# Hybrid decoder block on eight cores: the down projection once over all of K, as seven half products per block, instead of four times over a part of K

## The chip, the cores and the metric

The kernel runs on all 8 cores of one Trainium2 chip. Two cores share a batch entry, and each of them computes half of its 2048 rows (eight tiles of 128 rows), without talking to the other. The metric is the device time of the slowest core in microseconds, as the median of several runs.

## The reference, cut to what matters

One layer: RMSNorm, a combined input projection, sparse attention beside a gated spatial unit, a merge and an output projection with a residual add; then a SwiGLU feed-forward network. Only the last is touched:

```python
D_MODEL = 2048;  SEQ = 2048;  BATCH = 4
D_FF = 5632                                   # 44 chunks of 128
...
        x = x + merged @ w_out[l]
        h = _rmsnorm(x, norm2_g[l])
        x = x + (jax.nn.silu(h @ w_ffn_gate[l]) * (h @ w_ffn_up[l])) @ w_ffn_down[l]
```

## The kernel before

**Order.** A planner (`Order`, `plan_rest`, `plan_ffn`) writes one list of steps. Each engine's program goes through this list and issues, in its order, the steps that belong to it, with waits on semaphores whose counts the planner worked out. So the order of VectorE's work (DVE in the rows), of TensorE's (PE), and of the two DMA queues is fixed in advance: `weight_queue` on GpSimd (POOL) loads weight blocks into slots, `row_queue` on SP loads and stores everything else.

**Feed-forward network.** D_FF is cut into 22 pairs of 256 columns (f2), of which each has a gate and an up weight block (j = 0, 1). Pair 0 is computed plainly. Pairs 1 to 21 are computed by a Winograd form of Strassen's scheme: rows (512 and 512), columns (128 and 128) and K (1024 and 1024) are halved, and seven products P1 to P7 of half size (8 matmuls of 512 columns, in f16) take the place of eight. The sums of weights (`wsum`) and the sums of products (`gu`) are made by VectorE. The result a = silu(gate) * up goes to `aT`, in bf16, with 1024 rows in its free dimension.

**Down projection.** `aT` has room for 12 chunks. So the pairs are done in four passes (`PASSES = [6, 6, 6, 4]`), and after each the down projection runs over the K of that pass: for each of four blocks of 512 columns (dblk) and each weight block of up to 8 chunks, eight row tiles (tt), each with its own bank of PSUM, take 8 (or 4) matmuls of 512 columns at L1368. After the last weight block of a pass and dblk, VectorE adds the bank to the residual rows `x1` in SBUF (L2008), which stand there as f32 from the output projection to the end. In the last pass SP stores each such piece to `y_own` (L2131).

**Slots.** From the FFN on, weight blocks go round four slots of SBUF; the load of a block waits until the block four before it has been used. The loads convert f32 in DRAM to 16 bits in SBUF.

Of the kernel before, what the change touches and what calls it, by code (L numbers as in the profile page):

```python
# [35 lines left out]
PASSES = [6, 6, 6, 4]  # L36
# [753 lines left out]
def plan_rest(o, bl):  # L790
# [57 lines left out]
    def n2(tt):  # L848
        o.add('xnorm', 16 + tt, o.cnt['o'])
# [5 lines left out]
    for tt in range(8):  # L855
# [6 lines left out]
        d.add(0, lambda tt=tt: n2(tt))  # L862
    d.add(0, lambda: (o.add('xscale', 23), o.at.update(o_done=o.n)))

    f2s = [range(sum(PASSES[:i]), sum(PASSES[:i + 1])) for i in range(4)]
# [31 lines left out]
    plan_ffn(o, f2s, gu, dn)  # L897
# [5 lines left out]
def plan_ffn(o, f2s, gu, dn):  # L903
# [4 lines left out]
    def wsum(f2, j, what):  # L908
        o.add('wsum', f2, j, what)

    def after(f2, prod, j, nxt):
# [13 lines left out]
        elif prod == 'P2':  # L925
            out('silu11' if j == 0 else 'a11')
        elif prod == 'P7':
# [31 lines left out]
    for fp in range(4):  # L959
        for f2 in f2s[fp]:  # L960
            if f2 == 0:
                continue
            nxt = f2 + 1 if f2 + 1 in f2s[fp] else None
            bank = {}
            if f2 == f2s[fp][0]:
                o.turn = 0
            for prod in SLOTS:
                for j in range(2):
                    blk = gu[f2][j]
# [11 lines left out]
                    o.at['prod', f2, j, prod] = u.n  # L981
# [6 lines left out]
                    elif prod == 'P3':  # L988
                        o.bank_open[b] = ('c12', m + 1)
# [1269 lines left out]
```

## Time and profile before

| what | us |
|---|---|
| median of 3 runs | 2021.98 |
| lowest, highest | 2020.68, 2397.2 |
| the profiled execution | 2021.66 |
| its span (slowest core, core 1) | 2019.9 |
| spans of the eight cores | 2006.4 to 2019.9 |
| PE busy, of the span | 1964.5 (97%) |
| DVE busy, of the span | 1006.2 (50%) |
| mean granted clock of core 1 | 0.993 |

The profiled execution stands 0.3 us below the median. The span runs from the first to the last instruction of the slowest core, and the time of the execution is 1.8 us longer. The half products of gate and up (L1355, 508.5 us) and the down projection (L1368, 304.5 us) keep TensorE busy for 813 us at the end of it. Busy time of a matmul ends with a modelled end, so neighbouring matmuls overlap in it: where 512 columns are streamed back to back, the record of one is 0.379 us long and the next starts 0.216 us later.

### The profile page before, as it was taken

The page shows a single profiled execution, that of the slowest core. Times are in us where ns is not written, and L with a number is a line of the kernel's source. Part 1 is how long each engine was busy: PE and PEld are TensorE (multiplying, and loading weights), DVE is VectorE, ACT ScalarE, POOL GpSimd, SP SyncE. Part 2 cuts the span into 40 slices and gives each one's busy share as a digit, 9 for nine tenths or more (in the row PEclk, how much of TensorE's full clock was granted, in tenths as well). Part 3 has the DMA queues.
Part 4 walks back from the last instruction along what each step waited for, and adds up shares of the span by engine and source line. Part 5 has one row for each costly group of instructions (what it writes and reads, how often), then busy time and mean ns, then how long its engine had stood idle before and what let it go on. Part 6 is the DMA issues. An engine that isn't in the chain of part 4 may idle for free.

```text
span 2019.9 us, 32570 instructions; the slowest of 8 cores (2006.4 to 2019.9 us)
## 1 busy us (share of the span) xinstructions
PE 1964.5 (97%) x11766; PEld 1033.4 (51%) x11766; DVE 1006.2 (50%) x1779; ACT 635.5 (31%) x1127; POOL 132.9 (7%) x254
## 2 busy tenths in 40 slices
PE   4999999999999999999999999999999999999999
PEld 3895443334444555764458854444444444444444
DVE  2532212687888876016642465533554345533653
ACT  2643563879776654240000421100111001100110
POOL 0010001110000000000000000000000000000000
PEclk8999999999999999999999999999999999999999
DMA  8551237553443455842998444345443444435444
GB/s 212 174 115 25 42 92 130 111 109 71 104 116 95 113 126 139 207 86 49 245 225 212 80 84 84 73 76 101 80 89 63 85 91 93 77 70 101 80 88 174
DMA packets 77787, 221.61 MB, mean 110 GB/s; under 512 B 15232, under 2 KB 17920, under 8 KB 73280
## 3 DMA queue, kind: packets, MB, share of 16 engines
q0 software_dynamic: 36000, 137.37, 38.3%
q1 hardware_dynamic: 41632, 82.16, 12.3%
q8 instruction: 99, 1.62, 0.3%
q14 instruction: 56, 0.46, 0.1%
HBM read 328.27 MB, written 29.88 MB: 177 GB/s over the span
## 4 chain that ended last, share of the span: by engine, by line
PE 91%; DMA 4%; ACT 2%; DVE 1%; issue 1%; POOL 0%; ACTq 0%; DVEq 0%; POOLq 0%; SPq 0%
PE ps L1333 42%; PE ps L1355 25%; PE ps L1368 15%; PE ps L1419 2%; DMA arena<-w_in 2%; PE ps L1464 2%; PE ps L1450 2%; PE ps L1431 1%; PE ps L1391 1%; DMA arena<-w_out 1%; DVE arena L1687 1%; PE ps L1376 1%; ACT arena L1505 1%; DMA arena<-x_perm 1%; DMA arena<-escr 0%
## 5 line engine op out<-in xcount | busy, mean ns | idle before, releaser
L1333 PE MATMUL ps<-arena 128*128 128x512 bf16 (+3 forms) x5568 | 991.4, 333 | 11.7 <-DMA arena<-w_in 5.4
L1333 PEld LDWEIGHTS ps<-arena 128*128 128x128 bf16 (+2 forms) x5568 | 533.3, 99 | 371.1 <-issue 45.1
L1355 PE MATMUL ps<-arena 128*128 128x512 f16 x2352 | 508.5, 379 | 1.2 <-DVE arena L1952 1.2
L1355 PEld LDWEIGHTS ps<-arena 128*128 128x128 f16 x2352 | 230.1, 98 | 278.9 <-issue 1.6
L1368 PE MATMUL ps<-arena 128*128 128x512 bf16 x1408 | 304.5, 379 | 1.8 <-DVE arena L2001 1.8
L1368 PEld LDWEIGHTS ps<-arena 128*128 128x128 bf16 x1408 | 137.7, 98 | 168.2 <-issue 2.3
L2008 DVE TENSOR_TENSOR arena<-arena,ps 128x512 f32<-128x512 f32 x128 | 87.3, 688 | 212.2 <-PE ps L1368 212.2
L1792 DVE TENSOR_SCALAR_CACHE_REDUCE arena<-arena 128x2048 bf16<-128x2048 f32 (+6 forms) x112 | 172.7, 1542 | 5.2
L1567 ACT ACTIVATE arena<-ps,arena 128x512 bf16<-128x512 f32 (+1 forms) x272 | 160.1, 663 | 31.7 <-PE ps L1419 30.2
L1664 ACT ACTIVATE arena<-arena 128x512 f32<-128x512 f32 x63 | 39.8, 632 | 272.6 <-DVE arena L1978 150.6
L1651 ACT ACTIVATE arena<-ps 128x512 f32<-128x512 f32 x42 | 25.1, 599 | 316.0 <-PE ps L1355 316.0
L1587 ACT ACTIVATE arena<-ps,arena 128x512 bf16<-128x512 f32 (+1 forms) x160 | 96.5, 659 | 45.4 <-PE ps L1450 44.0
L2036 POOL DMA_DIRECT2D arena<-w_in x96 | 51.3, 541 | 813.8 <-PE ps L1333 735.1
L1731 DVE SCALAR_TENSOR_TENSOR arena<-ps,arena 128x512 bf16<-128x512 f32 (+1 forms) x52 | 39.0, 750 | 113.7 <-ACT arena L1548 113.6
L1687 DVE SCALAR_TENSOR_TENSOR arena<-arena 128x2048 bf16<-128x2048 f32 (+1 forms) x24 | 56.3, 2348 | 33.0 <-DMA arena<-c_g1b 11.5
L1505 ACT ACTIVATE arena<-arena 128x1536 bf16<-128x1536 f32 x8 | 11.9, 1486 | 189.1 <-DVE arena L1907 188.5
L1907 DVE SCALAR_TENSOR_TENSOR arena<-ps,arena 128x256 f32<-128x256 f32 x64 | 26.5, 423 | 70.8 <-PE ps L1333 64.4
L1969 DVE TENSOR_TENSOR arena<-arena,ps 128x512 f32<-128x512 f32 x42 | 28.9, 688 | 56.1 <-PE ps L1355 56.0
L1391 PE MATMUL ps<-arena 128*128 128x128 bf16 (+1 forms) x384 | 27.9, 230 | 28.4 <-DVE arena L1687 28.4
L1829 DVE TENSOR_TENSOR arena<-arena 128x512 bf16<-128x512 bf16 (+2 forms) x128 | 43.9, 360 | 23.3 <-ACT arena L1587 18.0
L1419 PE MATMUL ps<-arena 64*128 64x512 bf16 (+1 forms) x304 | 53.2, 374 | 2.3 <-ACT arena L1612 1.1
L1464 PE MATMUL ps<-arena 128*128 128x129 bf16 x576 | 51.1, 220 | 4.3 <-DVE arena L1829 3.8
(133 smaller groups left out, 1281.7 us busy)
## 6 DMA issues: line engine op xcount, KB each, us to landing
arena<-w_in POOLq DMA_DIRECT2D x96, 512.0 KB, 8.0
arena<-w_gate POOLq DMA_DIRECT2D x44, 512.0 KB, 6.7
arena<-w_up POOLq DMA_DIRECT2D x44, 512.0 KB, 8.8
arena<-x_perm SPq DMA_DIRECT2D x16, 1024.0 KB, 7.0
gscr<-arena SPq DMA_DIRECT2D x64, 256.0 KB, 2.9
arena<-gscr SPq DMA_DIRECT2D x64, 256.0 KB, 7.3
arena<-w_down POOLq DMA_DIRECT2D x16, 1024.0 KB, 7.5
arena<-x_perm SPq DMA_DIRECT2D x32, 256.0 KB, 16.0
```

The source lines that it names most:

```text
L1333: ins = e.matmul(out, lhs(c), rhs(c), start=(c == 0), stop=(c == u.mms - 1))
L1355: ins = e.matmul(psb[u.bank], lhs[:, c, :], rhs[:, c, :], start=(first and c == 0), stop=(c == 7), skip_group_check=not first)
L1368: ins = e.matmul(psb[tt], aT[:, f0 + c, tt * 128:(tt + 1) * 128], slot[:, c, :], start=(f0 + c == 0), stop=(last and c == nf - 1))
L1391: ins = e.transpose(pv[:, c * 128:(c + 1) * 128], xn[:, c0:c0 + 128], ident if m < 16 else ident16)
L1419: ins = e.matmul(psb[w.bank[i]][:, 0:wc], qiT[k // 4][64 * a:64 * a + 64, 8 * (k % 4) + g, :], kiT2[64 * a:64 * a + 64, c0:c0 + wc], start ...
L1464: ins = e.matmul(psb[w.bank][:, hh * 130:hh * 130 + 129], PT[w.n % 3][:, (j - g0) * 128:(j - g0 + 1) * 128], V[:, j, h, 0:129], start=(j = ...
L1567: e.activation(out=Rt[slots[i]][:, 0:wc], in_=psb[w.bank[i]][:, 0:wc], func=AF.Relu, scale=absw[:, x:x + 1]).then_inc(SEM['relu_a'])
L1587: e.activation(out=PT[w.n % 3][:, 0:wg], in_=psb[w.bank][:, 0:wg], func=AF.Exp, scale=SCALE, bias=csm[:, 4 + h:5 + h]).then_inc(SEM['ex'])
L1687: e.scalar_tensor_tensor(out=xn, in0=xb, scalar=sc[:, 2:3], in1=GB, op0=ALU.mult, op1=ALU.mult).then_inc(SEM['n_xn'])
L1792: link(e.tensor_scalar(out=hits[:, 0:Sk], in0=acc[k % 2][:, 0:Sk], scalar1=cMid, scalar2=None, op0=ALU.is_ge, op1=ALU.add, accum_out=cCnt))
L2008: e.tensor_tensor(out=x, in0=x, in1=psb[tt], op=ALU.add).then_inc(SEM['down'])
L2036: e.dma_start(out=ring[:, c0 * b.ncols:(c0 + n) * b.ncols], in_=weights[b.w][b.tile, :, r0 * b.ncols:(r0 + n) * b.ncols]).then_inc(SEM['w% ...
```

## The change

All 22 pairs are computed first. `aT` now holds all 44 chunks (`aT_lo`, `aT_hi`, in f16); the room comes from `x1`, whose finished rows are stored to a scratch tensor `xscr` in DRAM (`x1_store`) and read back piece by piece (`xin`).

The down projection then runs once. The output is cut in halves of rows (tiles 0 to 3, tiles 4 to 7) and each block of 256 columns (8 blocks, dblk) in halves of 128 columns; K is halved within each pair of chunks. Seven products P1 to P7, now of 128 columns, take the place of eight. For each of four quadrants qd (row tile qd with row tile qd + 4) seven sums stay open in PSUM, 28 in all, over three parts of K (8, 7 and 7 pairs of chunks, kb = 0, 1, 2). P1, P6, P2, P7 of a quadrant are in one bank, P5, P4, P3 in the next.

New work on VectorE: `asub` (once per pair, in place), `asum` (three operations per pair of chunks, into SBUF that the last pair of gate and up leaves), `dsum` (four weight sums for each of 24 weight blocks, numbered 1 to 4, the third in place in the slot), and `dout` (seven operations that bring the seven sums of a quadrant into four pieces of 128 columns of residual in a buffer `ob`, of which there are three). SP loads the residual into `ob` in two DMAs of 128 KB and stores the result in two.

```diff
-PASSES = [6, 6, 6, 4]
+NPAIR = 22
+KPARTS = [(0, 8), (8, 7), (15, 7)]
...
-        d.add(0, lambda tt=tt: n2(tt))
+        d.add(0, lambda tt=tt: (n2(tt), o.add('x1_store', tt, o.cnt['o'])))
...
-    for fp in range(4):
-        for f2 in f2s[fp]:
-            gu[f2] = (o.block('w_gate', f2, 256), o.block('w_up', f2, 256))
-        nch = 2 * PASSES[fp]
-        for dblk in range(4):
-            for f0 in range(0, nch, 8):
-                nf = min(8, nch - f0)
-                dn[fp, dblk, f0] = o.block('w_down', dblk, 512, row0=(2 * f2s[fp][0] + f0) * 128, K=nf)
-                o.todo[dn[fp, dblk, f0]] = 8
+    for f2 in range(NPAIR):
+        gu[f2] = (o.block('w_gate', f2, 256), o.block('w_up', f2, 256))
+    for dblk in range(8):
+        for kb, (l0, nl) in enumerate(KPARTS):
+            dn[dblk, kb] = o.block('w_down', dblk, 256, row0=256 * l0, K=2 * nl)
+            o.todo[dn[dblk, kb]] = 28
...
+DSLOTS = ['P1', 'P2', 'P7', 'P6', 'P5', 'P3', 'P4']
...
+            if j == 1:
+                o.add('asub', f2 - 1)
...
+            if nxt is None:
+                asums({'P1': 0, 'P6': 2, 'P2': 5, 'P7': 8, 'P5': 9, 'P4': 10, 'P3': 10}[prod])
+                if prod in ('P7', 'P5'):
+                    for what in ((1, 2) if prod == 'P7' else (3, 4)):
+                        o.add('dsum', 0, 0, what)
+    o.add('asub', NPAIR - 1)
+    for i in range(3):
+        o.add('xin', i)
+    for dblk in range(8):
+        for kb, (l0, nl) in enumerate(KPARTS):
+            blk = dn[dblk, kb]
+            for qd in range(4):
+                i = 4 * dblk + qd
+                for prod in DSLOTS:
                     o.use(blk)
-                    m = 2 * (f2 - 1) + j
-                    acc = {'P2': 'P1', 'P7': 'P6', 'P4': 'P6', 'P3': 'P5'}.get(prod)
-                    if acc is None:
-                        b = bank[prod, j] = o.take()
-                        free = o.bank_open[b]
-                    else:
-                        b = bank[acc, j]
-                        free = ({'P2': 'p1', 'P7': 'u2', 'P4': 'u3', 'P3': 'c22'}[prod], m + 1)
-                    u = Unit('prod', o.n, b, free, blk, (f2, j, prod), 0, m, 8)
+                    free = ('', 0)
+                    if kb == 0 and prod == 'P1':
+                        if dblk:
...
+                            free = ('dout', 7 * (i - 3))
...
+                if kb == 2:
+                    o.add('dout', i)
+                    if i and i + 2 < 32:
+                        o.add('xin', i + 2)
+                after_kb = (dblk, kb + 1) if kb < 2 else (dblk + 1, 0)
+                if after_kb[0] < 8:
+                    o.add('dsum', *after_kb, qd + 1)
+                if dblk == 0 and kb < 2:
+                    asums(min(NPAIR, 10 + 2 * (4 * kb + qd + 1)))
...
+        def down_product(dblk, kb, qd, prod, i):
+
+            l = KPARTS[kb][0] + i
+            w11, w12, w21, w22, t = wd_parts(dblk, kb)
+            t0 = slice(qd * 128, qd * 128 + 128)
+            t1 = slice(512 + qd * 128, 512 + qd * 128 + 128)
+            return {'P1': (a_chunk(2 * l)[:, t0], w11[:, i]), 'P2': (a_chunk(2 * l + 1)[:, t0], w21[:, i]),
+                    'P3': (asum[3 * l + 2][:, t0], w22[:, i]), 'P4': (a_chunk(2 * l + 1)[:, t1], t[4][:, i]),
+                    'P5': (asum[3 * l + 1][:, t0], t[1][:, i]), 'P6': (asum[3 * l][:, t0], t[2][:, i]),
+                    'P7': (a_chunk(2 * l)[:, t1], w12[:, i])}[prod]
...
+                    if prod == 'P7':
+                        q.wait_ge(H['asub'], l0 + nl)
+                        q.wait_ge(H['dt3'], n + 1)
+                    elif prod == 'P6':
+                        q.wait_ge(H['as'], 3 * (l0 + nl - 1) + 1)
+                        q.wait_ge(H['dt2'], n + 1)
+                    elif prod == 'P5':
+                        q.wait_ge(H['as'], 3 * (l0 + nl - 1) + 2)
+                        q.wait_ge(H['dt1'], n + 1)
+                    elif prod == 'P3':
+                        q.wait_ge(H['as'], 3 * (l0 + nl - 1) + 3)
+                    elif prod == 'P4':
+                        q.wait_ge(H['dt4'], n + 1)
+                    for i in range(nl):
+                        lhs, rhs = down_product(dblk, kb, qd, prod, i)
+                        ins = e.matmul(down_bank(qd, prod), lhs, rhs, start=(kb == 0 and i == 0 and prod in ('P1', 'P5')),
+                                       stop=(kb == 2 and i == nl - 1), skip_group_check=True)
...
+                elif kind == 'dsum':
+                    dblk, kb, what = p
+                    n = 3 * dblk + kb
+                    blk = down_blk[dblk, kb]
+                    w11, w12, w21, w22, t = wd_parts(dblk, kb)
+                    q.wait_ge(H['w%d' % o.slot_of[blk]], o.landed[blk])
+                    old = ((n - 2) // 3, (n - 2) % 3, 3)
+                    if what == 1:
...
+                        e.tensor_tensor(out=t[1], in0=w12, in1=w11, op=ALU.subtract).then_inc(SEM['dt1'])
+                    elif what == 2:
...
+                        e.tensor_tensor(out=t[2], in0=w22, in1=t[1], op=ALU.subtract).then_inc(SEM['dt2'])
+                    elif what == 3:
+                        q.wait_ge(H['dt1'], n + 1)
+                        e.tensor_tensor(out=w12, in0=w22, in1=w12, op=ALU.subtract).then_inc(SEM['dt3'])
...
+                        e.tensor_tensor(out=t[4], in0=w21, in1=t[2], op=ALU.subtract).then_inc(SEM['dt4'])
+                elif kind == 'dout':
+                    i = p[0]
+                    qd, y = i % 4, ob[i % 3]
+                    q.wait_ge(H['mm'], o.at['dprod', i // 4, 2, qd, DSLOTS[-1]] + 1)
+                    q.wait_ge(H['ob%d' % (i % 3)], 64 * (i // 3) + 32)
+                    e.tensor_tensor(out=y, in0=y, in1=down_bank(qd, 'P1').unsqueeze(1).broadcast_to([128, 4, 128]),
+                                    op=ALU.add).then_inc(SEM['dout'])
+                    q.wait_ge(H['dout'], 7 * i + 1)
+                    e.tensor_tensor(out=y[:, 1:4], in0=y[:, 1:4],
+                                    in1=down_bank(qd, 'P6').unsqueeze(1).broadcast_to([128, 3, 128]),
+                                    op=ALU.add).then_inc(SEM['dout'])
+                    e.tensor_tensor(out=y[:, 0], in0=y[:, 0], in1=down_bank(qd, 'P2'), op=ALU.add).then_inc(SEM['dout'])
+                    q.wait_ge(H['dout'], 7 * i + 2)
+                    e.tensor_tensor(out=y[:, 2:4], in0=y[:, 2:4],
+                                    in1=down_bank(qd, 'P7').unsqueeze(1).broadcast_to([128, 2, 128]),
+                                    op=ALU.add).then_inc(SEM['dout'])
+                    q.wait_ge(H['dout'], 7 * i + 4)
+                    y2 = y.rearrange("p (r c) n -> p c r n", r=2)[:, 1]
+                    e.tensor_tensor(out=y2, in0=y2, in1=down_bank(qd, 'P5').unsqueeze(1).broadcast_to([128, 2, 128]),
+                                    op=ALU.add).then_inc(SEM['dout'])
+                    e.tensor_tensor(out=y[:, 2], in0=y[:, 2], in1=down_bank(qd, 'P4'), op=ALU.add).then_inc(SEM['dout'])
+                    q.wait_ge(H['dout'], 7 * i + 5)
+                    e.tensor_tensor(out=y[:, 1], in0=y[:, 1], in1=down_bank(qd, 'P3'), op=ALU.add).then_inc(SEM['dout'])
...
+                elif kind == 'x1_store':
+                    tt, done = p
+                    q.wait_ge(H['o'], done)
+                    e.dma_start(out=Xscr[tt * 128:(tt + 1) * 128, :], in_=x1[tt]).then_inc(SEM['xst'], 16)
...
+                elif kind == 'xin':
+                    i = p[0]
+                    c0 = 256 * (i // 4)
+                    q.wait_ge(H['xst'], 128)
+                    if i < 3:
+                        q.wait_ge(H['amul'], 4 * (NPAIR - 1))
+                    q.wait_ge(H['ob%d' % (i % 3)], 64 * (i // 3))
+                    for row in range(2):
+                        r0 = 128 * (i % 4 + 4 * row)
+                        e.dma_start(out=ob[i % 3][:, 2 * row:2 * row + 2, :],
+                                    in_=Xscr[r0:r0 + 128, c0:c0 + 256].rearrange("p (c n) -> p c n", c=2)).then_inc(
+                                        SEM['ob%d' % (i % 3)], 16)
+                elif kind == 'dout':
+                    i = p[0]
+                    c0 = 256 * (i // 4)
+                    q.wait_ge(H['dout'], 7 * i + 7)
+                    for row in range(2):
+                        r0 = 128 * (i % 4 + 4 * row)
+                        e.dma_start(out=y_own[r0:r0 + 128, c0:c0 + 256].rearrange("p (c n) -> p c n", c=2),
+                                    in_=ob[i % 3][:, 2 * row:2 * row + 2, :]).then_inc(SEM['ob%d' % (i % 3)], 16)
+            for i in range(3):
+                q.wait_ge(H['ob%d' % i], 64 * (11 if i < 2 else 10))
 
```

**TensorE, inside the down projection, before**: from one block of 512 columns to the next. `s_down` counts VectorE's adds, `s_w` a weight slot's loads.

```order
L1368 MATMUL ps<-arena 128x512 [waits s_w1]
L1368 MATMUL ps<-arena 128x512 x31
L1368 MATMUL ps<-arena 128x512 [waits s_down,s_w2]
L1368 MATMUL ps<-arena 128x512 x7
L1368 MATMUL ps<-arena 128x512 [waits s_down]
```

**TensorE, the same place in the changed kernel**: the end of column block 0 and quadrant 0 of block 1. `s_dt1` to `s_dt4` count VectorE's four weight sums, `s_dout` its output operations.

```order
L1447 MATMUL ps<-arena 128x128 x153
L1447 MATMUL ps<-arena 128x128 [waits s_dout,s_w1]
L1447 MATMUL ps<-arena 128x128 x15
L1447 MATMUL ps<-arena 128x128 [waits s_dt3]
L1447 MATMUL ps<-arena 128x128 x7
L1447 MATMUL ps<-arena 128x128 [waits s_dt2]
L1447 MATMUL ps<-arena 128x128 x7
L1447 MATMUL ps<-arena 128x128 [waits s_dt1]
L1447 MATMUL ps<-arena 128x128 x15
L1447 MATMUL ps<-arena 128x128 [waits s_dt4]
L1447 MATMUL ps<-arena 128x128 x7
L1447 MATMUL ps<-arena 128x128 [waits s_dout]
```

Where TensorE waited for a bank and a weight block only, P7, P6, P5 and P4 of the first quadrant now each wait for a weight sum.

**VectorE, at the end of a pass, before**: the last products of a pair, the adds of the down projection, and the weight sums of the next pass.

```order
L2001 TENSOR_TENSOR arena<-arena 128x512 [waits s_silu,s_c12]
L2008 TENSOR_TENSOR arena<-arena,ps 128x512 [waits s_mm] x28
L1947 TENSOR_TENSOR arena<-arena 128x1024 [waits s_w2]
L1952 TENSOR_TENSOR arena<-arena 128x1024 [waits s_s1]
L1947 TENSOR_TENSOR arena<-arena 128x1024 [waits s_w5]
```

**VectorE, between two column blocks, in the changed kernel**: the last operation of quadrant 2's output, weight sum 3 (L2039), the seven operations of quadrant 3's output, weight sum 4 (L2044), and the first sums for the part of K after that (L2031, L2036). `s_ob` counts the loads and stores of a residual buffer.

```order
L2067 TENSOR_TENSOR arena<-arena,ps 128x128 [waits s_dout]
L2039 TENSOR_TENSOR arena<-arena 128x8x128
L2050 TENSOR_TENSOR arena<-arena,ps 128x512 [waits s_mm,s_ob0]
L2053 TENSOR_TENSOR arena<-arena,ps 128x384 [waits s_dout]
L2056 TENSOR_TENSOR arena<-arena,ps 128x128
L2058 TENSOR_TENSOR arena<-arena,ps 128x256 [waits s_dout]
L2063 TENSOR_TENSOR arena<-arena,ps 128x2x128 [waits s_dout]
L2065 TENSOR_TENSOR arena<-arena,ps 128x128
L2067 TENSOR_TENSOR arena<-arena,ps 128x128 [waits s_dout]
L2044 TENSOR_TENSOR arena<-arena 128x1024 [waits s_dt2]
L2031 TENSOR_TENSOR arena<-arena 128x896 [waits s_w2]
L2036 TENSOR_TENSOR arena<-arena 128x896 [waits s_dt1]
```

One add per tile has become seven operations per quadrant, and the weight sums that the next block needs stand between and behind them.

**SP, from the output projection to the second output, in the changed kernel**: before, 32 stores to `y_own` stood alone behind the last row here.

```order
L2273 DMA arena<-x_perm 128x512 x16
L2279 DMA xscr<-arena 128x2048 [waits s_o] x8
L2289 DMA arena<-xscr 128x256 [waits s_xst,s_amul]
L2289 DMA arena<-xscr 128x256 x5
L2298 DMA y_own<-arena 128x256 [waits s_dout]
L2298 DMA y_own<-arena 128x256
L2298 DMA y_own<-arena 128x256 [waits s_dout]
L2298 DMA y_own<-arena 128x256
L2289 DMA arena<-xscr 128x256 [waits s_ob0]
L2289 DMA arena<-xscr 128x256
```

The stores of x1 are behind all loads of x1, and each later residual load is behind the two stores of an output.

## Rows read from the trace of the kernel before

**Rows 1.** The page: busy time by engine, and TensorE's clock in 40 slices.

```profile
PE 1964.5 (97%) x11766; PEld 1033.4 (51%) x11766; DVE 1006.2 (50%) x1779; ACT 635.5 (31%) x1127; POOL 132.9 (7%) x254
...
PEclk8999999999999999999999999999999999999999
```

**Rows 2.** The page: the chain that ended last, by engine.

```profile
PE 91%; DMA 4%; ACT 2%; DVE 1%; issue 1%; POOL 0%; ACTq 0%; DVEq 0%; POOLq 0%; SPq 0%
```

**Rows 3.** The page: groups of instructions, busy us, mean ns, idle before.

```profile
L1368 PE MATMUL ps<-arena 128*128 128x512 bf16 x1408 | 304.5, 379 | 1.8 <-DVE arena L2001 1.8
...
L2008 DVE TENSOR_TENSOR arena<-arena,ps 128x512 f32<-128x512 f32 x128 | 87.3, 688 | 212.2 <-PE ps L1368 212.2
```

**Rows 4.** Waits from 1190 us to the end: total us, times, longest.

```profile
PE ps L1368 <- DVE arena L2001: 1.8, 1, 1.8
```

**Rows 5.** Timeline of TensorE at the transposes (start, us), and their weight loads by form.

```profile
1145.27 1.05 PE L1391 MATMUL ps<-arena 128*128 128x128 f16 x16 [1.01 <-DVE arena L1687]
1146.15 3.66 PE L1333 MATMUL ps<-arena 128*128 128x256 bf16 x32
...
L1391 PEld LDWEIGHTS ps<-arena 128*128 128x128 f16 x128 | 7.5, 97 | 4.2 <-issue 3.6
```

**Rows 6.** VectorE's groups by form, up to 1190 us: busy us, mean ns.

```profile
L1829 DVE TENSOR_TENSOR arena<-arena 128x512 bf16<-128x512 bf16 x72 | 29.5, 422 | 11.6 <-ACT arena L1587 8.8 <-DVE arena L1795 2.2 <-DVE arena L1817 0.2
...
L1844 DVE TENSOR_TENSOR arena<-ps,arena 128x384 bf16<-128x384 f32 x16 | 8.9, 558 | 1.7
...
L1856 DVE TENSOR_TENSOR arena<-arena 128x128 bf16<-128x128 f32 x8 | 1.7, 286 | 30.0 <-DMA arena<-c_tril 30.0
```

**Rows 7.** Timeline of VectorE: weight sums (L1952 waits for L1947), and behind a11.

```profile
1403.91 0.68 DVE L1947 TENSOR_TENSOR arena<-arena 128x1024 f16<-128x1024 f16 x1
1404.70 0.69 DVE L1952 TENSOR_TENSOR arena<-arena 128x1024 f16<-128x1024 f16 x1
1405.31 0.69 DVE L1947 TENSOR_TENSOR arena<-arena 128x1024 f16<-128x1024 f16 x1
...
1418.85 0.69 DVE L1973 TENSOR_TENSOR arena<-arena,ps 128x512 f32<-128x512 f32 x1 [0.97 <-PE ps L1355]
```

**Rows 8.** The chain that ended last, in order of time, from 1940 us.

```profile
1960.85 0.14 issue
1960.99 55.43 PE ps L1368 x256
...
2016.51 0.69 DVE arena L2008
```

**Rows 9.** DMA issues (KB each, median us to landing), and one issue on SP.

```profile
arena<-gscr SPq DMA_DIRECT2D x64, 256.0 KB, 7.3
...
y_own<-arena SPq DMA_DIRECT2D x32, 256.0 KB, 2.5
...
1963.74 0.34 SPq L2131 DMA_DIRECT2D y_own<-arena  x1
```

**Rows 10.** Busy time by stretch: engines, granted clock, DMA share, GB/s.

```profile
1205.00:1960.00 755.00, 753.03 (x3489) 341.24 (x3488) 365.06 (x557) 76.90 (x125) 54.61 (x104) 1.00 0.44 83
```

**Rows 11.** TensorE behind waits, and the stretch after each; the last three are core 2.

```profile
608.70 0.39 PE L1464 MATMUL ps<-arena 128*128 128x129 bf16 x4 [3.83 <-DVE arena L1829]
609.20:612.60 3.40, 3.40 (x10) 0.74 (x8) 2.66 (x6) 1.27 (x2) 0.00 (x0) 0.50 0.03 7
...
755.25 1.89 PE L1333 MATMUL ps<-arena 128*128 128x512 bf16 x8 [1.86 <-ACT arena L1619]
755.00:758.40 3.40, 3.15 (x27) 1.99 (x28) 2.21 (x9) 1.27 (x4) 0.00 (x0) 1.00 0.97 164
...
335.35 0.71 PE L1419 MATMUL ps<-arena 64*128 64x512 bf16 x4 [1.05 <-ACT arena L1612]
337.59 1.87 PE L1333 MATMUL ps<-arena 128*128 128x512 bf16 x4 [1.53 <-DMA arena<-w_in]
337.00:340.40 3.40, 2.81 (x8) 0.74 (x9) 0.65 (x2) 0.51 (x2) 0.00 (x0) 0.54 0.96 169
```

More of the change, by code:

```diff
@@ new lines, in plan_ffn @@
+    for f2 in range(1, NPAIR):
+        nxt = f2 + 1 if f2 + 1 < NPAIR else None
+        bank = {}
+        for prod in SLOTS:
+            for j in range(2):
+                blk = gu[f2][j]
+                o.use(blk)
+                m = 2 * (f2 - 1) + j
+                acc = {'P2': 'P1', 'P7': 'P6', 'P4': 'P6', 'P3': 'P5'}.get(prod)
+                if acc is None:
+                    b = bank[prod, j] = o.take()
+                    free = o.bank_open[b]
+                else:
+                    b = bank[acc, j]
+                    free = ({'P2': 'p1', 'P7': 'u2', 'P4': 'u3', 'P3': 'c22'}[prod], m + 1)
+                u = Unit('prod', o.n, b, free, blk, (f2, j, prod), 0, m, 8)
+                o.n += 1
+                o.at['prod', f2, j, prod] = u.n
+                o.at['prod_bank', f2, j, prod] = b
+                o.add('prod', u=u)
+                if prod == 'P2':
+                    o.bank_open[b] = ('silu', 4 * (f2 - 1) + 1) if j == 0 else ('amul', 4 * (f2 - 1) + 1)
+                elif prod == 'P4':
+                    o.bank_open[b] = ('c21', m + 1)
+                elif prod == 'P3':
+                    o.bank_open[b] = ('c12', m + 1)
+                after(f2, prod, j, nxt)
+                o.used(blk, u.n)
+            if nxt is None:
[3 more added lines that the diff above has]
+                        o.add('dsum', 0, 0, what)
@@ L1059, in build @@
     W = o.steps
-    ffn_first = {f2: sum(PASSES[:i]) for i in range(4) for f2 in range(sum(PASSES[:i]), sum(PASSES[:i + 1]))}
+    down_blk = {(b.tile, kb): i for i, b in enumerate(o.blocks) if b.w == 'w_down'
+                for kb, (l0, nl) in enumerate(KPARTS) if b.row0 == 256 * l0}
     ffn_blk = {(f2, j): i for i, b in enumerate(o.blocks) for j, w in enumerate(('w_gate', 'w_up'))
@@ L1075, in build @@
     w_up = din("w_up", [22, 128, 16 * 256])
-    w_down = din("w_down", [4, 128, 44 * 512])
+    w_down = din("w_down", [8, 128, 44 * 256])
     c_bf = din("c_bf", [128, 592])
@@ L1358, in tensor_engine @@
                     ins.then_inc(SEM['mm'])
-                elif kind == 'down':
-                    fp, dblk, f0, nf, tt, last = u.p
-                    if u.free[1]:
-                        q.wait_ge(H[u.free[0]], u.free[1])
-                    q.wait_ge(H['w%d' % o.slot_of[u.blk]], o.landed[u.blk])
-                    q.wait_ge(H['u'], 4)
-                    q.wait_ge(H['amul'], 4 * (sum(PASSES[:fp]) + (f0 + nf) // 2 - 1))
-                    slot = WIDE[o.slot_of[u.blk]]
-                    for c in range(nf):
-                        ins = e.matmul(psb[tt], aT[:, f0 + c, tt * 128:(tt + 1) * 128], slot[:, c, :],
-                                       start=(f0 + c == 0), stop=(last and c == nf - 1))
+                elif kind == 'dprod':
+                    dblk, kb, qd, prod = u.p
+                    l0, nl = KPARTS[kb]
+                    n = 3 * dblk + kb
+                    if prod == 'P1':
+                        for sem, count in ([u.free] if u.free[0] in ('', 'dout') else u.free):
+                            if count:
+                                q.wait_ge(H[sem], count)
+                        q.wait_ge(H['w%d' % o.slot_of[u.blk]], o.landed[u.blk])
+                        q.wait_ge(H['u'], 4)
+                    if prod in ('P1', 'P2', 'P4'):
+                        q.wait_ge(H['amul'], 4 * (l0 + nl - 1))
+                    if prod == 'P7':
[7 more added lines that the diff above has]
+                        q.wait_ge(H['dt1'], n + 1)
+                    elif prod == 'P3':
+                        q.wait_ge(H['as'], 3 * (l0 + nl - 1) + 3)
+                    elif prod == 'P4':
+                        q.wait_ge(H['dt4'], n + 1)
[3 more added lines that the diff above has]
+                                       stop=(kb == 2 and i == nl - 1), skip_group_check=True)
```

143 lines of the change are left out of this document (81 added, 62 removed).

## Prediction

> **What bounds the kernel now.** I read the page from the top. TensorE is busy 97% of the span at a granted clock of 2.4 GHz [rows 1], and the chain that ended last is 91% TensorE [rows 2]. The forecast is therefore a count of matmul time plus a list of the places where TensorE would stand still. The down projection is L1368: 1408 matmuls of 512 columns, 304.5 us, 0.216 us apart; VectorE adds each of its 128 finished tiles in one operation of 0.69 us, under other matmuls [rows 3]. Its whole idle time on TensorE is one wait of 1.8 us where the last pair of gate and up hands over [rows 4]. So the three hand-overs that the change removes cost nothing today, and the gate and up products keep their count and time.
>
> **Matmuls: what is removed and added.** Seven half products do 7/8 of the columns: 22 pairs of K tiles x 7 products x 4 quadrants x 8 column blocks = 4928 matmuls of 128 columns. Today 1408 x 0.2159 = 304.0 us. The price of a 128-column matmul with weights of its own is read from the transposes: 16 in a row take 1.05 us from the first start to the last end and the next matmul starts 0.88 us after the first (1146.15 against 1145.27) [rows 5], that is 0.055 to 0.056 us each. With 0.0558, 4928 x 0.0558 = 275.0 us. **Saved: 29.0 us**, 1.4% of the time, and this is all that the change can win. The row is a run of 16 and the new stage has hundreds in a row; from above the bound is the duration of one weight load, 0.098 us [rows 5]. I take 0.0558, since inside those 16 a weight load that could not keep up would have shown after the second.
> The Trainium skill speaks against the change here: "TensorE: Matmul & The Clock Gate", section "Back-to-back issue gap", gives about 81 ns per matmul for a sustained stream of weight load and matmul at 128 columns. An estimate by that figure is 399 us for the stage, 95 us more than today. The row above disagrees at 55 to 56 ns, over 16 matmuls.
>
> **VectorE: two prices.** An independent f16 sum of 1024 elements takes 0.685 us and the next starts 0.61 us after it; a dependent one starts 0.79 us after it (1403.91, 1404.70, 1405.31) [rows 7]. So an operation costs its duration less 0.08 where the next is independent, plus 0.10 where the next waits for it. Durations by width: f32 512: 0.69; 384: 0.56; 128: 0.286, so 256: 0.42; f16 128x512 two-byte operands: 0.42 [rows 3, 6].
> One 'dout' (the seven sums of a quadrant) is 512 wide and waited for (0.79), 384 (0.47), 128 (0.20), 256 and waited for (0.53), 256 (0.34), 128 (0.20), 128 (0.29): **2.82 us** instead of 0.69 us for a tile. 32 of them make 90 us, the 96 weight sums some 53 us, over 275 us: VectorE is not the bound on average. It is at the seam between two column blocks.
>
> **The seam, step by step.** Let 0 be the end of the last matmul of quadrant 0 in the third K part. A quadrant lasts 49 x 0.0558 = 2.73 us there, 56 x 0.0558 = 3.12 us in the first part, one product of it 0.446 us. VectorE starts 0.25 us after the matmul stream ends (0.09 after the modelled end, 2016.42 to 2016.51 [rows 8], and that end lies 0.16 behind the stream). Its order is fixed: dout, sum 1, dout, sum 2, dout, sum 3, dout, sum 4 of the next block's weights.
> VectorE: dout 0.25 to 3.07; sum 1; dout 3.59 to 6.41; sum 2; dout 6.93 to 9.75; sum 3 ends 10.36; dout 10.27 to 13.09; sum 4 ends 13.70.
> TensorE: quadrant 3 ends at 8.19, P1 and P2 of the next block run to 9.08. P7 needs sum 3: it starts at 10.46, **1.4 us late**. P7, P6, P5, P3 end at 12.25. P4 needs sum 4: with the 0.14 us of issue [rows 8] it starts at 13.84, **another 1.6 us late**. Without waits it would start at 8.19 + 6 x 0.446 = 10.87. Loss 2.97 us, at 7 seams 20.8 us. Behind sum 4 VectorE has 12 us free for the next block's sums, so parts two and three meet no wait, and the banks that P1 of each quadrant waits for have long been added.
> Into this goes the residual. Only two of the four loads of a seam are there beforehand. The third is issued behind dout one: two stores, two loads at 0.34 us an issue [rows 9], so at 3.07 + 0.1 + 1.36 = 4.53, and is wanted at 6.93; the fourth has the same 2.4 us. A 256 KB store lands in 2.5 us with the queues otherwise empty; gate rows of 256 KB, loaded in bursts, needed 7.3 us [rows 9]. Here weights take 0.44 of the DMA engines [rows 10]. I take 3.3 us, nearer the first, since only 512 KB are in flight: 0.9 us more per seam (both have the same slack, so the delay comes once). From below 0, from above 4.9. **Stalls: 3.9 x 7 = 27 us**, bounds 21 and 55.
>
> **The clock.** Each seam has 4 us of idle time within 6 us. On core 1 a wait of 3.83 us was followed by 3.4 us at 0.50, 1.2 GHz; a wait of 1.86 us alone left it at 1.00; on core 2 waits of 1.05 and 1.53 us with 0.7 us of work between were followed by 0.54 in the next 3.4 us [rows 11]. The seams look like the last. 3.4 us at half clock costs at most 1.7 us, less where it falls into the second wait. I take 1.1 us x 7 = **8 us**, bounds 0 and 24 (twice that length at every seam).
>
> **The two ends.** In the last pair VectorE gets ten 'asum' in between (each 0.53 + 0.34 + 0.34 = 1.2 us). Counting its queue, c22 of that pair is done at about 22.2 us of the pair where P3 wants it at 20.7: 1.6 us late. The old hand-over wait of 1.8 us [rows 4] goes, since the down products begin in banks that are free. These two cancel, and I cost the transition at nothing; if the order behind it ran late too it would cost 1 to 3 us. At the end today 3.6 us lie between the last matmul's stream and the end of the span (2016.26, 2019.9) [rows 8]. Then two douts are left, the second waits for its residual: 7.27 + 3.3 = 10.6, ends 13.4, stores 0.7 and lands 2.4 later: 16.5, less 8.2 for TensorE's end: 8.3 us. **+4.7 us**, bounds +3.5 and +8.
>
> **What costs nothing.** 'asub' (0.34 us once per pair) falls into the 0.97 us that VectorE waits behind a11 (before 1418.85) [rows 7]; cover gone, 0.34 x 21 = 7 us. The eight 1 MB stores of x1 go on SP's queue behind its last load, with nothing behind them until the residual loads, and are wanted only by the first a product, over 30 us later. Weight blocks: 24 loads, three blocks (over 32 us) ahead of use.
>
> **Sum** against the profiled execution, 2021.66 us (span 2019.9 and 1.8 around it; the median of the runs is 2021.98): -29.0 + 27 + 8 + 4.7 = +10.7, **2033 us**.
>
> **Rivals.**
> 1. The forecast, gain eaten by the seams: 2014 to 2052.
> 2. Residual loads land late, and that makes it slower by over 2%. Place: the third and fourth load of each seam. For it: 7.3 us of [rows 9], and a weight load is under way beside them. Against it: those loads came in bursts of 8 or more. It decides from 6.3 us on; at 7.3 us the seam costs 7.9 us, 55 in all, a last dout 4 us later, and the clock 8 to 12: 2021.7 - 29 + 55 + 9 + 8 = 2065.
> 3. The seams cost little (VectorE's sums shorter than their rows, or started sooner): 2021.7 - 29 + 4.7 = 1997. For it: VectorE is half free on average. Against it: sum 4 stands behind four douts, and 3 us would have to go from a chain of 13.7.
> 4. Weight loads are not hidden at 128 columns: 4928 x 0.098 = 483 us instead of 304, 2200 us. For it: one weight load per 128 columns is all that this stage does. Against it: [rows 5]. The Trainium skill's page "TensorE: Matmul & The Clock Gate" (section as above) would, by estimate, put it at about 2140.
>
> **How the numbers follow.** Forecast 0.75, late loads 0.12, small seams 0.08, bare weight loads 0.04, the rest 0.01. The likeliest gives 2033. The range, 2014 to 2066, goes from the seams' lower bound with no clock loss (2021.7 - 29 + 20.8 + 3.5 = 2017, some 3 us less for the durations) up to rival 2. Two per cent is about what a measurement of this kernel can tell from no change, 1981.5 and 2062.4. Faster by more asks for 40 us where 29 are the whole gain: 0.02. Slower by more: half of the late loads, the bare weight loads, a little of the forecast's tail: 0.12. Within: 0.86.
>
> **What would show it.** Matmuls of the down stage 0.056 us apart, 275 us in all; two waits of TensorE at each of 7 seams, released by VectorE's third and fourth weight sum, together 3 to 5 us; some of these followed by 1.2 GHz; VectorE's third or fourth dout waiting for the load from xscr by about a microsecond; 8 us between TensorE's end and the span's. Wrong would be: 0.08 us and more per matmul, waits of TensorE on weight loads or on 'asum' in the first block, or a gate and up stage longer than before.

## The result, and the profile after

The changed kernel takes **2080.2 us** against 2022.0 us before: the ratio is 1.0278, with a 95% interval of 1.0263 to 1.0292. 2033 us was forecast, with a range of 2014 to 2066; the measured time lies outside it, on the slow side. Some executions of most versions are longer, with a lower granted clock on the cores of one die; all medians, ratios and intervals here leave them out.

The page of the changed kernel, its busy times and its costliest groups (columns as in [rows 1, 3]; L1447 is the down projection, L1416 gate and up):

```profile
PE 1947.7 (94%) x15194; PEld 1189.3 (57%) x15286; DVE 1086.8 (52%) x2059; ACT 634.5 (31%) x1127; POOL 143.9 (7%) x274
...
PEclk9999999999999999999999999999999999889889
...
L1416 PE MATMUL ps<-arena 128*128 128x512 f16 x2352 | 508.1, 379 | 2.8 <-DVE arena L2134 1.6
...
L1447 PE MATMUL ps<-arena 128*128 128x128 f16 x4928 | 296.8, 226 | 65.0 <-DVE arena L2039 37.0
```

Where L1368 had 1.8 us of idle time [rows 3, 4], L1447 has 65.0 us. Its waits from 1700 us on, on the slowest core (core 2), in total us, times and longest:

```profile
DVE arena L2050 <- DMA arena<-xscr: 56.5, 13, 6.7
PE ps L1447 <- DVE arena L2039: 37.0, 7, 7.8
PE ps L1447 <- DVE arena L2044: 27.3, 6, 7.0
...
PE ps L1416 <- DVE arena L2134: 1.6, 1, 1.6
```

TensorE waits seven times for weight sum 3 (L2039) and six times for weight sum 4 (L2044, once of these in the first block, 1.0 us): the two places of the seam that were forecast. But VectorE stands there too, 56.5 us for residual loads. One seam, from the timeline of all engines (start us, us):

```profile
1779.87 0.69 DVE L2050 TENSOR_TENSOR arena<-arena,ps 128x512 f32<-128x512 f32 x1 [12.22 <-PE ps L1447]
...
1782.39 0.28 DVE L2067 TENSOR_TENSOR arena<-arena,ps 128x128 f32<-128x128 f32 x1
...
1782.74 0.81 SPq L2298 DMA_DIRECT2D y_own<-arena  x2
...
1783.19 0.68 DVE L2050 TENSOR_TENSOR arena<-arena,ps 128x512 f32<-128x512 f32 x1
1783.65 1.79 SPq L2289 DMA_DIRECT2D arena<-xscr  x2
...
1788.13 0.80 SPq L2289 DMA_DIRECT2D arena<-xscr  x2
...
1788.45 1.06 POOL L2186 DMA_DIRECT2D arena<-w_down  x2 [9.88 <-PE ps L1447]
...
1790.30 0.69 DVE L2050 TENSOR_TENSOR arena<-arena,ps 128x512 f32<-128x512 f32 x1 [3.36 <-DMA arena<-xscr]
...
1793.84 3.57 PE L1447 MATMUL ps<-arena 128*128 128x128 f16 x32 [5.05 <-DVE arena L2039]
...
1796.40 0.69 DVE L2050 TENSOR_TENSOR arena<-arena,ps 128x512 f32<-128x512 f32 x1 [2.70 <-DMA arena<-xscr]
...
1799.94 3.36 PE L1447 MATMUL ps<-arena 128*128 128x128 f16 x30 [2.53 <-DVE arena L2044]
```

An output takes 2.80 us (1779.87 to 1782.67; 2.82 was worked out). The third one starts 10.4 us after the first, at 1790.30, since its residual was issued from 1783.65 to 1785.44 and was there 4.8 us after that, at 1790.21. The fourth residual goes into the buffer of the first output, so its load waits until the two stores of that output (issued from 1782.74) have landed. They landed at 1788.04; the load went out at 1788.13, next to a weight block (1788.45), and landed at 1796.31. In all seven seams of this core the fourth load goes out 0.1 us or less after that landing. The 32 matmuls from 1793.84 take 3.57 us where they would take 1.95 at full speed. The granted clock of the same core (columns as in [rows 10]):

```profile
1779.00:1793.00 14.00, 9.80 (x176) 9.62 (x173) 8.79 (x23) 0.00 (x0) 1.06 (x2) 0.95 0.84 143
1793.00:1797.00 4.00, 3.16 (x31) 3.19 (x32) 1.30 (x3) 0.00 (x0) 0.00 (x0) 0.50 1.05 202
...
1708.00:2070.00 362.00, 296.90 (x4930) 294.19 (x4927) 148.62 (x349) 1.26 (x2) 22.33 (x43) 0.90 0.54 104
```

The clock stands at 0.50 (1.2 GHz) while the 32 matmuls run, and at 0.90 on average over the down projection, where it was 1.00 [rows 10]. DMA issues in that stretch (KB each, median us to landing):

```profile
arena<-w_down POOLq DMA_DIRECT2D x29, 512.0 KB, 7.1
arena<-xscr SPq DMA_DIRECT2D x64, 128.0 KB, 5.1
y_own<-arena SPq DMA_DIRECT2D x64, 128.0 KB, 3.9
```

**The account of core 2.** The stage runs from 1708.1 to 2069.8 us, 361.7 us. From the starts of its 4928 matmuls: 4928 x 0.0559 = 275.4 us; 15 stalls, 67.8 us in all, 1.8 of them in the first block (1.0 for weight sum 4, and 0.8 at 1741.4 us in the middle of a product, where TensorE waits for no semaphore); 368 matmuls at 0.107 instead of 0.056, 18.6 us. Behind it come 9.2 us. Core 2 had a span of 2015.5 us before. 2015.5 - 28.6 (304.0 to 275.4) + 67.8 + 18.6 + 5.6 (9.2 for 3.6) = 2078.9 us, its span now; the 1.6 us wait ahead of the stage took the place of the 1.8.

### The profile page after: what moved, and what is told of

It is laid out like the page before. It is cut to its first block, busy times and chain, and to the rows that moved or that the text cites. A ratio compares the mean times of both kernels' runs of the same rounds, so it can differ in the third digit from the quotient of the medians.

```text
span 2078.9 us, 40173 instructions; the slowest of 8 cores (2030.7 to 2078.9 us)
## 1 busy us (share of the span) xinstructions
PE 1947.7 (94%) x15194; PEld 1189.3 (57%) x15286; DVE 1086.8 (52%) x2059; ACT 634.5 (31%) x1127; POOL 143.9 (7%) x274
## 4 chain that ended last, share of the span: by engine, by line
PE 81%; DMA 8%; DVE 5%; ACT 3%; issue 2%; SPq 0%; DVEq 0%; POOL 0%; ACTq 0%; POOLq 0%
PE ps L1394 40%; PE ps L1416 23%; PE ps L1447 9%; DMA arena<-xscr 3%; PE ps L1498 2%; DMA y_own<-arena 2%; DMA arena<-w_in 2%; PE ps L1543 2%; PE ps L1529 2%; PE ps L1510 1%; PE ps L1470 1%; DMA gscr<-arena 1%; DVE arena L1766 1%; DMA arena<-w_out 1%; PE ps L1455 1%
## 5 line engine op out<-in xcount | busy, mean ns | idle before, releaser
L1394 PE MATMUL ps<-arena 128*128 128x512 bf16 (+3 forms) x5478 | 974.5, 331 | 14.1 <-DMA arena<-w_in 2.6
L1416 PE MATMUL ps<-arena 128*128 128x512 f16 x2352 | 508.1, 379 | 2.8 <-DVE arena L2134 1.6
L1416 PEld LDWEIGHTS ps<-arena 128*128 128x128 f16 x2352 | 230.0, 98 | 280.8 <-issue 3.7
L1447 PE MATMUL ps<-arena 128*128 128x128 f16 x4928 | 296.8, 226 | 65.0 <-DVE arena L2039 37.0
L1447 PEld LDWEIGHTS ps<-arena 128*128 128x128 f16 x4928 | 294.3, 102 | 67.7 <-issue 67.5
L2050 DVE TENSOR_TENSOR arena<-arena,ps 128x512 f32<-128x512 f32 x32 | 22.0, 686 | 144.5 <-PE ps L1447 88.0
L2125 DVE TENSOR_TENSOR arena<-arena,ps 128x512 f32<-128x512 f32 x42 | 28.9, 688 | 58.4 <-PE ps L1416 58.2
L2186 POOL DMA_DIRECT2D arena<-w_gate x44 | 23.3, 534 | 471.0 <-PE ps L1416 405.2
```

The costliest lines, as they stand in the source:

```text
L1394: ins = e.matmul(out, lhs(c), rhs(c), start=(c == 0), stop=(c == u.mms - 1))
L1416: ins = e.matmul(psb[u.bank], lhs[:, c, :], rhs[:, c, :], start=(first and c == 0), stop=(c == 7), skip_group_check=not first)
L1447: ins = e.matmul(down_bank(qd, prod), lhs, rhs, start=(kb == 0 and i == 0 and prod in ('P1', 'P5')), stop=(kb == 2 and i == nl - 1), skip_ ...
L2186: e.dma_start(out=ring[:, c0 * b.ncols:(c0 + n) * b.ncols], in_=weights[b.w][b.tile, :, r0 * b.ncols:(r0 + n) * b.ncols]).then_inc(SEM['w% ...
```

## The experiments

What TensorE lost inside the down projection, on the slowest core of each profile (from the starts of its matmuls; "slow" are those about 0.107 us apart, "end" is from the last matmul to the end of the span). The time is the median of the executions; a version marked "one execution" has only the profiled one.

| kernel | time, us | stalls, us | slow matmuls | end, us |
|---|---|---|---|---|
| before | 2022.0 | 1.8 | | 3.6 |
| changed | 2080.2 | 67.8 | 368 | 9.2 |
| sums first | 2033.5 | 25.1 | 139 | 10.3 |
| seven buffers | 2022.1 | 24.6 | 23 | 6.1 |
| both | 2004.6 | 10.9 | 32 | 6.1 |
| both, output in two halves | 1997.9 | 5.5 | 1 | 4.9 |
| changed, few weight loads (one execution) | 2043.8 | 32.9 | 166 | 10.0 |
| changed, wide rows (one execution) | 2049.7 | 39.1 | 302 | 7.6 |
| changed, stores on ScalarE (one execution) | 2094.1 | 73.1 | 272 | 8.9 |

The kernel before was run again beside the versions with several executions, and their ratios are to that: 2024.9 us beside "sums first", "seven buffers" and "both", 2023.0 beside "both, output in two halves".

### Weight sums ahead of the outputs

```diff
+                if kb == 2 and qd == 0 and dblk < 7:
+                    for what in (1, 2, 3, 4):
+                        o.add('dsum', dblk + 1, 0, what)
                 if kb == 2:
                     o.add('dout', i)
...
-                after_kb = (dblk, kb + 1) if kb < 2 else (dblk + 1, 0)
-                if after_kb[0] < 8:
-                    o.add('dsum', *after_kb, qd + 1)
+                if kb < 2:
+                    o.add('dsum', dblk, kb + 1, qd + 1)
```

> The changed kernel (2080), with one move on VectorE's list: the four weight sums of the next column block stand in front of the first output of a seam instead of behind each of the four. Theory A (the seam is a queue on VectorE in which late residual loads hold up the weight sums that TensorE waits for): the waits on weight sums 3 and 4, 64 us on core 2, go entirely; what is left is a wait of the fourth quadrant's P1 for the fourth quadrant's output, about 2 us per seam, and one low-clock stretch at most; 2005 to 2020. Theory B (the late loads themselves cost the time, whatever stands behind them, since the banks are needed too): TensorE's waits move to the banks and stay at 40 us or more; 2050 to 2070.

Measured: 2033.5 us, ratio to the kernel before 1.0041 (1.0017 to 1.0065), outside the ranges of both theories. The waits on weight sums at the seams are gone, and 47 us with them. What is left on core 2 is four waits of 4 to 7 us, all of P1 of the fourth quadrant on the output that stood there before it, as this one from the timeline of TensorE shows (L2069 is the last operation of an output):

```profile
1837.81 3.51 PE L1449 MATMUL ps<-arena 128*128 128x128 f16 x60
1848.49 1.76 PE L1449 MATMUL ps<-arena 128*128 128x128 f16 x15 [7.17 <-DVE arena L2069]
```

The place was expected, the size (about 2 us) was not: it takes residual loads that land later than I allowed. Theory A holds for most of the loss. A part of theory B is true: once a load is late enough, the bank waits as well.

### Seven residual buffers, VectorE's order unchanged

```diff
+            if i >= self.first_ffn + 44:
+                return last[(i - self.first_ffn - 44) % 3]
...
-    for i in range(3):
+    for i in range(7):
         o.add('xin', i)
...
-                    if i and i + 2 < 32:
-                        o.add('xin', i + 2)
+                    if i and i + 6 < 32:
+                        o.add('xin', i + 6)
...
-        ob = [R(off, 2 * KB, F32, "p (c n) -> p c n", c=4) for off in (93.5, 175.5, 177.5)]
+        ob = [R(off, 2 * KB, F32, "p (c n) -> p c n", c=4) for off in (93.5, 175.5, 177.5, 199.5, 201.5, 203.5, 205.5)]
```

> The changed kernel with seven residual buffers instead of three (the down weights go round three slots instead of four, which frees the room), so that all residuals of a seam are loaded before it; VectorE's order stays as it is. Theory A: VectorE waits for no load; each seam keeps the 3.0 us of its own queue (1.4 and 1.6 us), 21 us in all, the clock costs 0 to 12 us; with an end shorter by about 3 us that is 2010 to 2028. Theory B: the same. Theory C (the stalls come from weight loads that are late or collide, not from the residual): no change or worse with three slots, 2075 or more.

Measured: 2022.1 us, ratio 0.9985 (0.9974 to 0.9997), as theory A has it. VectorE waits for no residual load any more. A seam of core 5 from the timeline of TensorE (L2041 is weight sum 3, L2046 weight sum 4), and then the whole stage by engines, clock and DMA (columns as in [rows 10]):

```profile
1789.81 5.19 PE L1449 MATMUL ps<-arena 128*128 128x128 f16 x90
1796.59 1.95 PE L1449 MATMUL ps<-arena 128*128 128x128 f16 x32 [1.59 <-DVE arena L2041]
1799.89 2.28 PE L1449 MATMUL ps<-arena 128*128 128x128 f16 x38 [1.36 <-DVE arena L2046]
```

```profile
1717.00:2018.00 301.00, 279.02 (x4924) 276.24 (x4922) 149.66 (x353) 1.26 (x2) 23.55 (x45) 0.99 0.65 130
```

The idle times here count from the modelled end of a matmul. Counted from the end of the stream, the two stalls of most seams are 1.40 and 1.52 us, 21 us in all: the 1.4 and 1.6 us of the prediction. And with these two the clock does not fall, in none of the 56 seams (seven on each of eight cores): six cores have 0 or 1 slow matmuls, and the 23 or 24 of the other two stand in the first block, behind a wait of 2.7 or 3.0 us and one of 0.9 or 0.8 us there. Weight blocks with one slot fewer cost nothing that shows. Theory C falls.

### Both

The two edits above together.

> Both edits. Theory A: no wait of TensorE at any seam, clock 1.00 throughout the down projection; 2080 less 64 of waits, 18 of clock and 3 at the end, 1995 (1990 to 2000), below the kernel before. Theory C: 2030 or more.

Measured: 2004.6 us, ratio 0.9896 (0.9867 to 0.9926), faster than the kernel before, as theory A has it, but 10 us more than it expected for the slowest core, and outside its range. No core waits at a seam; spans go from 1984.1 to 2004.5 us. Part of the difference lies in core 6 (the next slowest core has 1999.3 us), where TensorE stands still in the middle of a product, ahead of a matmul that waits for no semaphore:

```profile
1887.83 8.20 PE L1451 MATMUL ps<-arena 128*128 128x128 f16 x144
1900.20 2.04 PE L1451 MATMUL ps<-arena 128*128 128x128 f16 x23 [4.17 <-issue]
```

### The changed kernel with the later weight loads left out

```diff
-            self.slot_loads[s] += 1 if self.blocks[i].K <= 8 else 2
+            if self.first_ffn is None or i < self.first_ffn + 48:
+                self.slot_loads[s] += 1 if self.blocks[i].K <= 8 else 2
...
-            self.add('wload', i, s, after)
+            if self.first_ffn is None or i < self.first_ffn + 48:
+                self.add('wload', i, s, after)
```

> The changed kernel in which only the first four blocks of the down weights are loaded; the loads of the other twenty are left out and the blocks reuse what the slots hold. It asks why a residual load takes 5.1 us (median) and not the 3.3 us of the prediction. If it is the weight blocks under way on the same DMA engines: the median falls to 3 us or less, VectorE's wait for xscr from 56 us to under 15, the time to 2025 to 2040. If it is the load itself (1 KB rows, two stores in front of it on the same queue): it stays at 4.5 us or more, and the time above 2065.

Measured, one execution: 2043.8 us. Waits (total us, times, longest) and then landings (KB each, median us) on its slowest core; L2052 is the first operation of an output:

```profile
PE ps L1449 <- DVE arena L2041: 21.2, 7, 4.2
DVE arena L2052 <- DMA arena<-xscr: 15.9, 12, 2.9
PE ps L1449 <- DVE arena L2046: 9.4, 7, 2.9
```

```profile
arena<-xscr SPq DMA_DIRECT2D x64, 128.0 KB, 3.4
y_own<-arena SPq DMA_DIRECT2D x64, 128.0 KB, 2.2
```

A residual load takes 3.4 us here instead of 5.1, and VectorE's wait falls from 56.5 to 15.9 us. So a third of the landing time, and most of the wait, is the company of the weight blocks. But 3.4 us is not the "3 us or less" expected, the wait is not under 15 us, the time lies between the two ranges, and the stalls at the seams stay 11 us above the 21 of the seven buffers: with three buffers the residual is late without weight blocks too. The 3.3 us that the prediction took is about what a load takes with no weight block beside it.

### The changed kernel with wide scratch rows

```diff
-    Xscr = nc.dram_tensor("xscr", [1024, 2048], F32, kind="Internal").ap()
+    Xscr = nc.dram_tensor("xscr", [8, 4, 128, 2, 256], F32, kind="Internal").ap()
...
+                    e.dma_start(out=ob[i % 3].rearrange("p c n -> p (c n)"),
+                                in_=Xscr[i // 4, i % 4].rearrange("p r n -> p (r n)")).then_inc(
+                                    SEM['ob%d' % (i % 3)], 16)
```

> The changed kernel (2080), with the scratch rows laid out by column block, so that a residual piece is one load of 256 KB with 2 KB per partition instead of two of 128 KB with 1 KB; the eight stores of x1 write rows of 1 KB. If a residual load is slow because of its small rows and its second issue, it lands about 1.5 us sooner and seven seams give back 10 to 20 us: 2055 to 2070. If it is slow because of what is in flight beside it, 2072 to 2085.

Measured, one execution: 2049.7 us, a larger gain than was expected of it. But the load does not land 1.5 us sooner: one load of 256 KB lands 5.0 us after its issue, about as long as each of the two of 128 KB took (5.1 us); what is saved is the second issue and half of the rows. VectorE's wait for the residual is halved:

```profile
DVE arena L2050 <- DMA arena<-xscr: 27.1, 11, 4.5
```

### The changed kernel with the output stores on ScalarE's queue

The eight lines of `dout` that store to `y_own` move, unchanged, from SP's program to ScalarE's.

> The changed kernel with three buffers and VectorE's order as they are, but the stores of the output issued by ScalarE's queue instead of SP's. Then SP no longer waits for an output before it may issue the next residual load: the third load of a seam goes out as soon as its buffer's last store has landed, 30 us early, and only the fourth is late. If the place of the loads in the queue is what made them late, TensorE's stalls fall from 64 to 35 to 45 us and the time to 2035 to 2055. If the landing time alone is, they stay above 60 and the time above 2070.

Measured, one execution: 2094.1 us, no gain that shows. The slowest core overstates the loss: on core 6 gate and up, which the edit does not touch, took 524.7 us instead of 508.1. On cores 0 to 5 it took its usual time; their spans are 2045.7 to 2066.8 us and their stalls 43 to 62 us, where the changed kernel has 2030.7 to 2078.9 us and 37 to 69 us. Both theories are wrong by halves. The stalls at weight sum 3 are now 1.1 to 1.8 us, mostly 1.40 (1.23 from the modelled end), the bare queue: the third load comes early. The fourth has to wait until the buffer's store has landed, and it is late by as much as before and more. The worst seam, TensorE and VectorE of core 6 (L2052 is weight sum 4 here, L2058 the first operation of an output):

```profile
1939.81 3.57 PE L1447 MATMUL ps<-arena 128*128 128x128 f16 x61
1944.61 1.95 PE L1447 MATMUL ps<-arena 128*128 128x128 f16 x32 [1.23 <-DVE arena L2047]
1956.47 0.69 DVE L2058 TENSOR_TENSOR arena<-arena,ps 128x512 f32<-128x512 f32 x1 [12.01 <-DMA arena<-xscr]
1960.02 2.29 PE L1447 MATMUL ps<-arena 128*128 128x128 f16 x20 [13.46 <-DVE arena L2052]
```

So the place in the queue made the third load late, but not the fourth. At all 56 seams of the eight cores the fourth load goes out 0.1 us or less after the stores of the first output have landed, and it lands 2.9 to 13.7 us after that (median 6.9). In the seam above it went out at 1942.72 and landed at 1956.38, beside a weight block issued at 1943.04 and the residual of the next seam issued at 1944.58; without weight blocks the same pair of loads took 3.6 to 5.4 us on all cores. The limit is the round of store, landing, load and landing for one of three buffers within a seam. Why a load beside others takes 13 us in one seam and 4 in another stays open, and the comparison rests on one profile.

### Both edits, and the output in two halves

On top of "both": the first four operations of an output wait for P6, the fourth product, which completes their bank, and the last three for P4.

```diff
-                    q.wait_ge(H['mm'], o.at['dprod', i // 4, 2, qd, DSLOTS[-1]] + 1)
+                    q.wait_ge(H['mm'], o.at['dprod', i // 4, 2, qd, 'P6'] + 1)
...
+                    q.wait_ge(H['mm'], o.at['dprod', i // 4, 2, qd, 'P4'] + 1)
                     q.wait_ge(H['dout'], 7 * i + 4)
                     y2 = y.rearrange("p (r c) n -> p c r n", r=2)[:, 1]
```

> The kernel with both edits (sums first, seven buffers; 2004.6), and the first four output operations of a quadrant wait only for its first four products, which fill one bank, instead of for all seven. The chain behind the last matmul falls from 2.8 to about 1.9 us. If the end of the program is this chain and a store, the end shrinks from 6.1 to 5.2 us, or a little more since the last quadrant's chain need not queue behind the one before it; 2003, at most 2 us less. If the seams still held something, the stalls of the down projection (1 to 11 us per core) would shrink as well; I expect them to stay, since they begin in the middle of a product where TensorE waits for no semaphore.

Measured: 1997.9 us, ratio 0.9865 (0.9839 to 0.9892). This is the lowest median, 1.3% below the kernel before. The end is 4.9 us, 1.2 less than in "both". The median is 7 us below that of "both", more than the 2 us expected; the shorter chain accounts for the 1.2. The rest is less time lost in the middle of products (at most 4.0 us on a core, where it was 8.0), which I cannot tie to the edit. The two kernels were not run side by side and the intervals of their ratios overlap, so only the shorter end is shown to come from the edit.

## Why the prediction was wrong, point by point

- **What the change can win**: right (the terms of the sum add up to 2032.4, not 2033, and the weight load in [rows 5] is 0.097 us, not 0.098; neither matters). 4928 matmuls of 128 columns are 0.0559 us apart (0.0558 from [rows 5]), 275.4 us for 304.0. Not one of 4928 showed an unhidden weight load; the 81 ns of the Trainium skill, "TensorE: Matmul & The Clock Gate", section "Back-to-back issue gap", are not borne out by this stream either.
- **VectorE's prices and the seam's own queue**: right. An output takes 2.80 us, and with loads out of the way the seam costs 1.40 and 1.52 us, 21 us in all, against 20.8.
- **The residual loads: here it failed.** The step was "I take 3.3 us, nearer the first, since only 512 KB are in flight: 0.9 us more per seam". A load landed in 5.1 us in the median and the pair needed longer to issue: 1.79 us in the seam above, where the sum had 0.68. Stalls of 66 us at the seams instead of 27, the difference of 39 us being the largest error. It was the rival "residual loads land late" that came true, at 9.4 us per seam on the slowest core, which is even beyond its 7.9. Two things were wrong. The prediction knew that weight blocks land at the same time, but priced them with the lower row: 5.1 us it was, against 3.4 without them. And it said that third and fourth load have the same slack, so that the delay comes once. That left out what the fourth load waits for: the landing of the first output's stores, whose buffer it takes. With 2.5 us for a store this would have cost nothing; in the seam above the stores needed 5.3. On the prediction's timetable (its 0 is 1779.62) the third load is issued by 5.8 instead of 4.5 and lands at 10.6 instead of 7.8; the fourth is issued by 9.3 instead of 7.9 and lands at 16.7 instead of 11.2. So VectorE waits twice, 3.36 and 2.70 us.
- **The clock**: it fell behind the stalls, as forecast, but the size was wrong: 8 us was taken, 18.6 us came. The likeness of the seams to the waits of 1.05 and 1.53 us in [rows 11] does not hold where they cost only their own queue: with stalls of 1.40 and 1.52 us and 1.8 us of work between, the clock fell in none of 56 seams. The 18.6 us came with the longer stalls, so this error follows from the one before it; no run has the 3.9 us per seam that the prediction assumed, so its 8 us for that case is not tested.
- **The two ends**: the hand-over wait of 1.6 us on c22 (L2134) came as worked out, in place of the 1.8. The end grew by 5.6 us for 4.7 forecast.
- **What costs nothing**: gate and up stayed at 508.1 us (508.5 before), and the stores of x1 disturbed nothing that shows. The first block loses 1.8 us (1.0 for weight sum 4, 0.8 in the middle of a product), which was not in the sum.

With the measured sizes in the same sum the forecast would have been: 2021.7 - 28.6 + 67.8 + 18.6 + 5.6 = 2085 us; the median is 2080.2, and core 2, from which these sizes are, had been 4 us below the slowest core before. The list of terms was complete to within a few microseconds; one term was mis-sized, and it pulled the clock with it. The upper row alone would not have saved it: the rival with 7.3 us per load was priced at 2065 us, 15 too few, as it too let the delay come only once.

## What to carry to other kernels

Where a reduction in matmul time is bought with work at a seam, write the seam down as a timetable of all queues that take part, with the buffer's whole round (store, landing, load, landing, use) and not the load alone. Take the landing time of a DMA from rows with the same traffic beside it. What the next stage needs first must not stand behind work that can be late: here moving four small sums forward gave back 47 of 58 us, four more buffers all 58, and both turned a loss of 2.8% into a gain of 1.0%, with the output in two halves 1.3%.

## What the runs showed of the hardware that I had not expected

**TensorE standing in the middle of a product.** In the dense stream of pairs of weight load and matmul it stopped, at the same few places of the program on different cores, for 0.2 to 4.3 us, up to 8.0 us on a core ("both"), and the profile says "issue". These places wait for no semaphore. In the kernel without later weight loads there was none on any of the eight cores. But with the weight blocks in place they are rare too where TensorE waits long at the seams: at most one per core, up to 0.8 us, in the changed kernel, and a single one of 0.3 us on one of eight cores with the stores on ScalarE. So the weight loads alone do not make them. On the core shown above ("both", core 6) the packets of queue q8, which carries instructions, are 16 KB each and come every 4 to 10 us; ahead of the stop of 4.3 us above the last one began at 1885.1 us and the next only at 1897.8, and TensorE went on at 1900.2. The DMA queues of that core from 1886 to 1897 us:

```profile
q1 hardware_dynamic: 1224, 1.12, 46.2%
q0 software_dynamic: 154, 0.48, 24.0%
q14 instruction: 1, 0.01, 0.2%
```

No packet of q8 is among them, while residual loads took 9.4 us and weights up to 12.6 to land. That late instruction fetch causes these stops is what these numbers suggest, and not shown: the fetch itself was not varied.

**The clock at short stops.** Two stops of 1.4 and 1.5 us with 1.8 us of work between left it at 2.4 GHz in all 56 seams of the seven-buffer kernel; with the stops of 3 to 8 us of the changed kernel some 180 to 430 matmuls per core ran at 1.2 GHz, 9 to 22 us.
